# One block from the output projection to the gate, with w2's low half on GpSimd and rows gathered two experts ahead

## What was changed

Stages d, e, o and f become functions for each engine, called one after the other inside one block, so that the waits between them are semaphores only. All eight tiles of p @ w_ple are taken in stage d, through two buffers of one tile each, stored to HBM and loaded again tile by tile in stage f. The weights w1 and w3 of an expert are loaded, split and multiplied in two halves of four rows of channels each (both matrices in each half) and no longer one matrix after the other; the next rows are turned between the two halves of the up product. w_pg is loaded once expert 29's down product is done, and split at the end of stage e. GpSimd subtracts the low half of w2. Rows are gathered two experts ahead and no longer one. In the functions of stage d the product p @ w_ple is reordered, and expert 0's weights are loaded earlier.

```diff
-        ple_d = dram("ple_scratch", [4, P, D])
-        pT_d = dram("pT_scratch", [P, 4 * PLE])
+        ple_d = dram("ple_scratch", [NT, P, D])
...
-            return r[:, at:at + 4096].rearrange("p (a k n) -> p a k n", a=2, k=KD)
+            return r[:, at:at + 4096].rearrange("p (b a k n) -> p b a k n", b=2, a=2, k=4)
...
+        def load_w13(eng, e, b):
+            for a, w in ((0, w1), (1, w3)):
+                eng.dma_start(w13_raw[e % 3][:, b, a], w[e].rearrange("(p b k) n -> p b k n", b=2, k=4)[:, b]).then_inc(w13_loaded[e % 3][b], 16)
...
+        def d_sp(sp):
...
+            for t in range(NT):
+                sp.wait_ge(s["dple"], t + 1)
+                sp.dma_start(ple_d[t], ple_b[t % 2]).then_inc(s["dple_stored%d" % (t % 2)], 16)
+                if t == 0:
+                    load_w13(sp, 2, 0)
+                    load_w13(sp, 2, 1)
+                if t == 1:
+                    sp.wait_ge(s["dtok_zero"], 16)
+                    load_w2(sp, 2)
...
+            def ple_out(t):
+                act.wait_ge(s["dple_psum"], t + 1)
+                if t >= 2:
+                    act.wait_ge(s["dple_stored%d" % (t % 2)], 16 * (t // 2))
...
+        def e_sp(sp):
...
+            sp.wait_ge(s["ey_psum"], E - 2)
+            for k in range(0, KD, 2):
+                load_wpg(sp, k)
...
+        def e_pool(pool):
...
+            pool.wait_ge(s["didx"], 1)
+            gather(0)
+            gather(1)
+            for e in range(E + 2):
+                if e + 2 < E:
+                    gather(e + 2)
+                if e >= 2:
+                    pool.wait_ge(s["ey"], e - 1)
+                    if e >= 3:
+                        pool.wait_ge(s["ey_stored"], 16 * (e - 2))
+                    pool.indirect_dma_start(y_d, bass.IndirectOffsetOnAxis(ap=to_[:, e - 2:e - 1], axis=0), yb[e % 2], None,
+                                            bounds_check=2 * S - 1, oob_is_err=False).then_inc(s["ey_stored"], 16)
+                if e + 1 < E:
+                    low_w2(pool, e + 1)
...
+            for e in range(E):
+                up(e, 0)
+                if e + 1 < E:
+                    flip_x(e + 1)
+                up(e, 1)
+                if e >= 1:
+                    down(e - 1)
...
+        with nc.Block() as block:
+            @block.sync
+            def _(sp):
+                d_sp(sp)
+                e_sp(sp)
+                o_sp(sp)
+                f_sp(sp)
```

More of the change, by code:

```diff
@@ new lines, in d_pe, with flip_s, flip_mix, router @@
+        def d_pe(pe):
+            def flip_s(t):
+                if t >= 1:
+                    pe.wait_ge(s["dmixn"], t)
+                if t >= 4:
+                    pe.wait_ge(s["ddest"], t - 3)
+                for f in range(2):
+                    last = pe.transpose(PS[:, 2, f * P:(f + 1) * P], sT[:, f, t * P:(t + 1) * P], ident[:, :])
+                last.then_inc(s["ds_tr"], 1)
+            def flip_mix(t):
+                pe.wait_ge(s["dmixn"], t + 1)
+                if t >= 1:
+                    pe.wait_ge(s["dmixT"], t)
+                for k in range(KD):
+                    last = pe.transpose(PS[:, k // 4, (k % 4) * P:(k % 4 + 1) * P], mixn[t % 2][:, k * P:(k + 1) * P], ident[:, :])
+                last.then_inc(s["dmix_tr"], 1)
+            def router(t):
+                pe.wait_ge(s["dhn"], t + 1)
+                if t >= 1:
+                    pe.wait_ge(s["dhnT"], t)
+                for k in range(KD):
+                    last = pe.transpose(PS[:, 5 + k // 4, (k % 4) * P:(k % 4 + 1) * P], hn[t % 2][:, k * P:(k + 1) * P], ident[:, :])
+                last.then_inc(s["dhn_tr"], 1)
+            def logits(t):
+                pe.wait_ge(s["dhnT"], t + 1)
+                if t >= 1:
+                    pe.wait_ge(s["dmask"], t)
+                for k in range(KD):
+                    last = pe.matmul(PS[:, 7, 0:EG + E], hnT[t % 2][:, k * P:(k + 1) * P], wr[:, k, :], start=k == 0, stop=k == KD - 1)
+                last.then_inc(s["dlg_psum"], 1)
+            def ranks(t):
+                pe.wait_ge(s["dmask"], t + 1)
+                if t >= 1:
+                    pe.wait_ge(s["dmsum"], t)
+                pe.wait_ge(s["dmixn"], min(t + 4, NT))
+                pe.matmul(PS[:, 2, 256:256 + E], upper, mm, start=True, stop=False)
+                pe.matmul(PS[:, 2, 256:256 + E], ones, msum, start=False, stop=True).then_inc(s["drank_psum"], 1)
+            flip_s(0)
+            flip_mix(0)
+            def out_product(t, half):
+                for n, k in list(enumerate((2, 3, 4, 5, 6, 7, 0, 1)))[4 * half:4 * half + 4]:
+                    if t == 0 and k < 2:
+                        pe.wait_ge(s["dw_hi"], k + 1)
+                        pe.wait_ge(s["dw_lo"], k + 1)
+                    hi, lo = [m[t % 2][:, k * P:(k + 1) * P] for m in (mixT_hi, mixT_lo)]
+                    for b in range(2):
+                        c = slice(b * 512, (b + 1) * 512)
+                        pe.matmul(PS[:, 3 + b, :], hi, wout_hi[:, k, c], start=n == 0, stop=False)
+                        pe.matmul(PS[:, 3 + b, :], hi, wout_lo[:, k, c], start=False, stop=False)
+                        last = pe.matmul(PS[:, 3 + b, :], lo, wout_hi[:, k, c], start=False, stop=n == KD - 1)
+                if half:
+                    last.then_inc(s["dh_psum"], 1)
+            def flip_p(n):
+                if n == 0:
+                    pe.wait_ge(s["dp_loaded"], 16 * NT)
+                    pe.wait_ge(s["dmixT"], NT)
+                else:
+                    pe.wait_ge(s["dpT"], 1)
+                for m in range(8):
+                    last = pe.transpose(PS[:, m // 4, (m % 4) * P:(m % 4 + 1) * P], ptile[4 * n + m // 2][:, (m % 2) * P:(m % 2 + 1) * P],
+                                        ident[:, :])
+                last.then_inc(s["dpT_psum"], 1)
+            def embed(t):
+                if t == 0:
+                    pe.wait_ge(s["dwple_loaded"], 16)
+                    pe.wait_ge(s["dpT"], 2)
+                    pe.wait_ge(s["dh"], NT)
+                if t >= 2:
+                    pe.wait_ge(s["dple"], t - 1)
+                for b in range(2):
+                    for k in range(2):
+                        last = pe.matmul(PS[:, (3, 0)[t % 2] + b, :], pT[:, t, k * P:(k + 1) * P], wple[:, k, b * 512:(b + 1) * 512],
+                                         start=k == 0, stop=k == 1)
+                last.then_inc(s["dple_psum"], 1)
+            pe.wait_ge(s["dconst"], 1)
+            for t in range(NT + 2):
+                if t + 1 < NT:
+                    flip_s(t + 1)
+                if t < NT:
+                    pe.wait_ge(s["dmixT"], t + 1)
+                    if t >= 1:
+                        pe.wait_ge(s["dh"], t)
+                    out_product(t, 0)
+                if t + 1 < NT:
+                    flip_mix(t + 1)
+                if t == NT - 1:
+                    flip_p(0)
+                if t == NT:
+                    embed(0)
+                if 1 <= t <= NT:
+                    router(t - 1)
+                if t < NT:
+                    out_product(t, 1)
+                if t >= 2:
+                    ranks(t - 2)
+                if t == NT - 1:
+                    flip_p(1)
+                if t == NT:
+                    embed(1)
+                if 1 <= t <= NT:
+                    if t == 1:
+                        pe.wait_ge(s["dwr_loaded"], 64)
+                    logits(t - 1)
+                if t == NT:
+                    embed(2)
+            for t in (3, 4):
+                embed(t)
+            pe.wait_ge(s["ddest"], NT)
+            pe.wait_ge(s["dmsum"], NT)
+            pe.matmul(PS[:, 7, 128:128 + E], ones, msum, start=True, stop=True)
+            embed(5)
+            pe.wait_ge(s["dtok_loaded"], 16)
+            pe.transpose(PS[:, 6, 0:E], tokrow[0:E, :], ident[0:E, 0:E]).then_inc(s["dtok_tr"], 1)
+            embed(6)
+            embed(7)
@@ new lines, in high_wpg, with low_wpg @@
+        def high_wpg(act, k):
+            act.wait_ge(s["fw_loaded%d" % (k // 2 * 2)], 16)
+            act.activation(wpg_k(k, "hi"), wpg_k(k, "raw"), ACT.Copy).then_inc(s["fw_hi"], 1)
+        def low_wpg(dve, k):
+            dve.wait_ge(s["fw_hi"], k + 1)
+            dve.tensor_tensor(wpg_k(k, "lo"), wpg_k(k, "raw"), wpg_k(k, "hi").bitcast(fp32), ALU.subtract).then_inc(s["fw_lo"], 1)
+        bpg = R2[:, 4096:4096 + D]
+        def e_sp(sp):
+            for e in range(E):
+                for b in range(2):
+                    if e + 3 < E:
+                        sp.wait_ge(s["eup_psum"], 2 * e + b + 1)
+                        load_w13(sp, e + 3, b)
+                if e >= 1 and e + 2 < E:
+                    sp.wait_ge(s["ey_psum"], e)
+                    load_w2(sp, e + 2)
+            sp.wait_ge(s["ey_psum"], E - 2)
+            for k in range(0, KD, 2):
+                load_wpg(sp, k)
+            sp.wait_ge(s["ey_psum"], E - 1)
```

(267 more changed lines are left out.)

983 lines of the change are left out of this document (320 added, 663 removed).

## The computation

```python
h = h + mix @ w_out[i]
h = h + hierarchical_moe(rms_norm(h, ln2[i]), w_rg[i], b_rg[i], w_rexp[i], b_rexp[i],
                         w1[i], w3[i], w2[i])
h = h + jax.nn.sigmoid(h @ w_pg[i] + b_pg[i]) * (p[i] @ w_ple[i])
...
def expert_block(args):
    tok, e = args
    xb = xpad[tok]
    hb = jax.nn.silu(xb @ w1[e]) * (xb @ w3[e])
    return hb @ w2[e]
```

## Baseline

| what | before |
|---|---|
| median of three runs | 1209.58 us |
| time of the profiled execution | 1209.85 us |
| its span | 1208.1 us |
| TensorE busy over the span | 1042.2 us (86%) |
| TensorE busy, 720 to 740 us | 9.84 of 20 us, granted clock 0.61 |
| TensorE busy, 860 to 900 us | 37.19 of 40 us, granted clock 1.00 |
| VectorE, ScalarE, GpSimd busy, 860 to 900 us | 32.55, 30.37, 19.30 us |
| DMA share and rate, 860 to 900 us | 0.90, 349 GB/s |
| TensorE busy, 1060 to 1080 us | 2.85 of 20 us, granted clock 0.67 |
| TensorE busy, 1100 to 1150 us | 49.76 of 50 us, granted clock 1.00 |
| DMA share, 1100 to 1150 us | 0.45 |
| scatters' wait for the landing of the one before, 780 to 1020 us | 60.8 us in 11 waits |
| TensorE's wait for the low half of the rows, 780 to 1020 us | 14.0 us in 22 waits |
| an indirect gather, a scatter, issue to landing, same stretch | 10.3 us, 9.4 us |

### One profiled run, no edit

One profiled execution on the slowest core, in us unless ns is written; L12 is line 12 of the kernel. 1 busy time (PEld: TensorE's weight loads), 2 busy tenths in 40 slices (PEclk: granted clock), 3 DMA queues, 4 the chain that ended last, 5 costly groups with the idle time before them and its releaser, 6 DMA issues. The chain is left out here.

```text
span 1208.1 us, 13523 instructions
## 1 busy us (share of the span) xinstructions
PE 1042.2 (86%) x4782; PEld 757.5 (63%) x4782; DVE 696.4 (58%) x1098; ACT 502.3 (42%) x722; POOL 362.3 (30%) x496
## 2 busy tenths in 40 slices
PE   7999999958999896569889847999999999919997
PEld 4455555536776686538778616877777777705886
DVE  0222222235878766664565526988888888715653
ACT  1332233243332332152122136877877777604111
POOL 0233333332659870100021211444344444200000
PEclk9999999978999998779899778999999999968999
DMA  9000000001100007244000774999988999538331
GB/s 338 23 22 22 23 22 5 5 4 19 36 1 2 1 1 196 50 123 166 35 36 19 228 242 171 365 366 354 352 342 342 346 356 360 209 118 323 105 122 53
DMA packets 62859, 178.27 MB, mean 148 GB/s; under 512 B 21587, under 2 KB 29846, under 8 KB 54582
## 3 DMA queue, kind: packets, MB, share of 16 engines
q1 hardware_dynamic: 44704, 153.04, 34.8%
q0 software_dynamic: 9776, 16.94, 3.8%
q10 hardware_dynamic: 8310, 7.41, 2.1%
HBM read 162.46 MB, written 31.07 MB: 160 GB/s over the span
## 5 line engine op out<-in xcount | busy, mean ns | idle before, releaser
L422 PE MATMUL PS<-R 128*128 128x480 f32 x336 | 138.7, 566 | 0.0
L1542 POOL DMA_INDIRECT y_scratch<-R,sm x32 | 53.2, 1664 | 187.0 <-ACT R L1558 114.9
L422 PEld LDWEIGHTS PS<-R 128*128 128x128 f32 x336 | 62.8, 190 | 66.2 <-issue 66.2
L704 ACT ACTIVATE R<-PS,small 128x128 f32<-128x128 f32 (+7 forms) x64 | 47.4, 740 | 119.1 <-DVE small L722 107.8
L1531 POOL DMA_INDIRECT R<-xf_scratch,sm x32 | 78.7, 2461 | 49.5 <-POOLq L80 26.3
L799 PE MATMUL PS<-RQKV,R 128*128 128x128 f32 x576 | 77.2, 281 | 1.2 <-DVE R L750 1.2
L774 PE MATMUL PS<-RQKV 96*128 96x512 f32 (+3 forms) x192 | 76.0, 507 | 2.1 <-PEq L80 2.1
L1655 PE MATMUL PS<-R_r 128*128 128x512 f32 x192 | 75.6, 394 | 0.0
L1655 PE MATMUL PS<-RQKV_r,R_r 128*128 128x512 f32 x192 | 75.1, 391 | 0.0
L185 POOL TENSOR_TENSOR R<-R,small 128x768 f32<-128x768 f32 x15 | 27.2, 1810 | 157.8 <-DVE R L373 157.2
L799 PEld LDWEIGHTS PS<-RQKV,R 128*128 128x128 f32 x576 | 71.6, 197 | 1.6 <-issue 1.4
(11 more groups left out here) (388 smaller groups left out, 2544.4 us busy)
## 6 DMA issues: line engine op xcount, KB each, us to landing
RQKV<-in_w_dram SPq DMA_DIRECT2D x66, 1024.0 KB, 15.0
R<-in_w_dram SPq DMA_DIRECT2D x30, 1024.0 KB, 15.5
R<-in_x_dram SPq DMA_DIRECT2D x16, 512.0 KB, 5.3
RQKV<-y_scratch SPq DMA_DIRECT2D x15, 512.0 KB, 5.6
R<-in_w_in_dram SPq DMA_DIRECT2D x8, 720.0 KB, 10.9
R<-in_w_out_dram SPq DMA_DIRECT2D x4, 1024.0 KB, 12.1
xf_scratch<-R SPq DMA_DIRECT2D x8, 512.0 KB, 2.7
R<-in_w_pg_dram ACTq DMA_DIRECT2D x8, 512.0 KB, 14.5
```

The lines of the kernel that those rows point to most:

```text
L422: last = pe.matmul(zp[c], xT[t % 2][:, k * P:(k + 1) * P], win[:, k, c * ZC:(c + 1) * ZC], start=k == 0, stop=k == KD - 1)
L1542: pool.indirect_dma_start(y_d, bass.IndirectOffsetOnAxis(ap=to_[:, e - 2:e - 1], axis=0), yb[e % 2], None, bounds_check=2 * S - 1, oob_is_ ...
```

## Forecast, written ahead of the run

Gains were expected mainly at the gaps around the experts; between them TensorE was busy 93% and the DMA engines over 90%. End 20, start 10 and experts 3 sum to 33 us: 1176 us, range 1158 to 1197.

## On the chip

Slower: a run takes 6.8% more time than it did.

The kernel after takes 1292.03 us (median of four runs, 1291.02 to 1294.82) against 1210.16 us before: a ratio of 1.0684 with a 95% interval of 1.0657 to 1.071. It is 82 us slower; 34 us faster was forecast. The profiled execution's span is 1290.2 us (1208.1 us before).

What follows compares the result with a forecast made beforehand.

Steps and rivals of the forecast that it cites:

- GpSimd's load against the period: Among the experts: GpSimd's indirect DMAs (2.5 + 1.7 us) and 3.6 us subtraction, about 8.7 us with issues, fit under about 10.1 us.
- The rival that was named: GpSimd's subtraction takes 6 us, setting an 11.4 us period; 32 experts add 42 us against 30 won: 1221 us; slower 0.04.
- The experts' own gain: Turning rows inside the up product removes TensorE's 0.6 us wait; 0.1 us taken for each expert, 3 us in all.
- The end: Last expert's eviction to gate products: 43.4 us shrinks to an estimated 20 us; gain 23 us, less 3 us, so 20 us.
- a low clock: Gate products start at a low clock after the idle time, taking 3 us off the 23 us gain.
- The start: Before the first up product: the gather no longer waits for the block's end; about 14 us, less embedding-tile stores, 10 us taken.
- the two gaps: The stretches before the first up product and between last expert and gate; gains of 10 us and 20 us were taken.

## Afterwards

### Why the prediction was wrong

The main cause of the outcome: GpSimd's subtraction of w2's low half for the next expert stood ahead of the next gather and could not start before ScalarE had made the high half of w2, its last work of an expert. The gathers left late, and TensorE waited 96.4 us in 15 waits for rows. The experts took 431.9 us instead of 331.8. With the subtraction alone put back on VectorE the kernel took 1179.99 us; with it kept on GpSimd, but for the expert whose high half was long ready, 1184.51 us; the changed kernel took 1292.03 us and the one before 1210.16 us.

**The step that failed: GpSimd's load against the period.** The prediction summed GpSimd's work to 8.7 us an expert, found it under the period of about 10.1 us, and took the experts for 3 us faster. The sum was short: the subtraction was priced at 3.6 us by a row that multiplies a tile with itself, and took 4.5 to 4.9 us; with the subtraction one expert later, where it did not wait for its input, GpSimd's work for an expert filled 10.2 us. But that was not what cost the time; the step put the wait of the subtraction for its input, and of the gather behind it, at nothing. GpSimd took its queue in order, so what counts is also when each item can start. The chain was: ScalarE's high half ends at 906.98 us, subtraction to 911.99, gather issued at 912.15, rows turned at 920.73, and 13.4 us later, two experts on, ScalarE's high half of w2 ends again. It closes on itself over two experts, because rows were gathered two ahead: 27.2 us a pair. With rows gathered one ahead it closed over one expert, 23.0 us each, and the kernel took 1568.06 us. The Trainium skill, PSUM — Partial Sum Buffer, section Engine vs sequencer instructions, states that the queues of ScalarE, VectorE and GpSimd are strictly first in, first out. By that rule the gather cannot pass the waiting subtraction, and this trace agrees: the gather whose buffer was free at 895.7 us left at 912.15, right behind the subtraction's end.

**The rival that was named.** The prediction's way to a slower kernel was a subtraction of 6 us that gives GpSimd a period of 11.4 us, at 1221 us. The subtraction took 4.5 to 4.9 us, and this was not the cause: with the same subtraction one expert later GpSimd ran rounds of 10.2 us and the kernel, at 1184.51 us, was faster than before. The loss came from a wait, in 13.5 us rounds with GpSimd busy 26 of 40 us.

**The experts' own gain was right in direction.** It forecast 3 us from turning rows inside the up product, which was to remove TensorE's wait for the rows' low half. With the subtraction back on VectorE the experts took 323.0 us, 8.8 us less than before, with the DMA share at 1.00 instead of 0.90 in the stretch from 860 to 900 us. The wait for the low half did go, but from 740 to 1050 us of that run TensorE waited 14.2 us in 23 waits for the product of the activations on VectorE, where before it waited 0.8 us in 2; so the gain is not shown to be that of the wait. Which part of the change gave it, the turn's place or the halved weights, was not separated.

**The end.** Between the last expert and the gate a gain of 23 us was taken, as the load of w_pg and the products p @ w_ple leave that gap, less 3 us for a low clock. Measured: 16.3 us between the last eviction and the first gate product, less 1.4 us in the gate. The mechanism held; 27.1 us remained instead of 20. Of these 7 us, 4.2 belong to the second tile: its rows are added and turned before the first gate product as well, so that this starts at 1188.0 us, though the first tile's low half was ready at 1183.8 us. The rest was not traced. The low clock did show: 0.71 from 1184 to 1196 us, then 1.00.

**The start.** For the first gather, which no longer waits for the meeting of all engines, 10 us were taken; 3.1 us came. In the other runs, with the same stage d, it was 5.3 to 11.7 us, so the size of this term is loose. The first gather left at 719.27 us, before at 723.46: the meeting of the engines went, but ScalarE asked for the token table only at 709.51 us (704.42 before), behind the eviction of an embedding tile that had waited 7.2 us for the store of an earlier one. The prediction named this cost, took 4 of 14 us for it, and made it too small.

So the two gaps brought 18 us net, of 30 forecast, and the experts cost 100 us instead of bringing 3. With the subtraction put back on VectorE the kernel came within 4 us of the forecast of 1176 us, but in part by luck: in that run the start brought 5.8 us of 10 and the end 15.5 of 20, and the experts' 8.8 us, of which 3 had been forecast, made up for it.

### What to carry to other kernels

Before work is moved to an engine with free time, look at what it waits for and at what stands behind it in that queue: place it so that its input is ready when its turn comes, or behind everything that others wait for. A sum of durations under the period proves nothing for an engine that also issues the gathers on which the next item depends. When every engine has slack and the period still grows, follow one late transfer back to its issue, and read what the issuing engine did just before.

### What the runs showed of the hardware

**VectorE and GpSimd shut each other out.** With the subtraction on GpSimd one expert later, GpSimd's ran from 939.90 to 944.50 us. VectorE's timeline in that run:

```profile
940.06 0.41 DVE L1697 TENSOR_TENSOR R<-R,PS 128x256 f32<-128x256 f32 x1
940.38 6.27 DVE L1169 TENSOR_TENSOR RQKV_r<-RQKV,RQKV_r 128x2048 fp32r<-128x2048 f32 x1
946.58 0.41 DVE L1703 TENSOR_TENSOR R_r<-PS,R_r 128x256 fp32r<-128x256 f32 x1
946.91 2.28 DVE L1169 TENSOR_TENSOR RQKV_r<-RQKV,RQKV_r 128x2048 fp32r<-128x2048 f32 x1
```

The subtraction that began at 940.38 ended at 946.65, which is 2.15 us after GpSimd's ended, and one left alone takes 2.28: it stood until GpSimd was done. Operations that take one input from PSUM were not held (0.41 us, as ever). The other way round, GpSimd's gather of 944.66 took 2.90 us and ended 0.9 us after VectorE's subtraction; in the changed kernel a gather with no such subtraction beside it took 1.03 us (at 922.42). The Trainium skill, SBUF — State Buffer, section Who interferes with whom, states that a VectorE instruction with two inputs in SBUF contends with a GpSimd instruction that reads SBUF; the trace agrees, with 6.27 us against 2.28.

**So the move did not relieve VectorE.** Windows of the two runs, first with the subtraction on VectorE, then on GpSimd one expert later (length, then busy time of TensorE, its weight loads, VectorE, ScalarE, GpSimd, each with a count; granted clock, DMA share, GB/s):

```profile
940.00:980.00 40.00, 38.35 (x186) 30.91 (x185) 34.34 (x24) 32.61 (x29) 12.50 (x9) 1.00 1.00 365
```

```profile
940.00:980.00 40.00, 38.25 (x183) 30.23 (x183) 40.00 (x21) 32.15 (x28) 38.09 (x12) 1.00 0.97 362
```

VectorE has three instructions fewer and is occupied all 40 us, by standing. At the end of the experts such standing reached TensorE: VectorE's subtraction that began at 1028.58 us took 7.36 us and ended at 1035.94, 2.15 us after GpSimd's next subtraction (1029.20 to 1033.79), and TensorE then waited 5.71 us for VectorE. In time the move brought nothing: the four runs with the subtraction on GpSimd took 1181.88 to 1186.55 us, the four with it on VectorE 1174.35 to 1181.65 us.
